# Strassen's seven products in the MLP's second projection, weight sums on GpSimd

## The chip, the cores and the metric

The program runs on one core of a Trainium2 chip. The metric is the device time of one execution in microseconds (us). Every figure of a trace is from one profiled execution, in which the core's engines are recorded: TensorE (PE; its weight loads PEld), VectorE (DVE), ScalarE (ACT), GpSimd (POOL) and SyncE (SP), which issues the weight loads.

## The reference

Two transformer layers follow each other on 256 tokens of width 2048, all in float32. The change lies in the first layer's MLP:

```python
def squared_relu_mlp(h, w1, w2):
    return jnp.square(jax.nn.relu(h @ w1)) @ w2

# first layer, after the token mixing:
h = rmsnorm(x, norm_mlp[l])
x = x + squared_relu_mlp(h, w_mlp_in[l], w_mlp_out[l])
return rmsnorm(x, norm_final)      # the second layer's input
```

`w_mlp_in` is 2048 x 8192, `w_mlp_out` 8192 x 2048. The second layer modulates its input with `mod = silu(c) @ w_ada + b_ada`, and the kernel works out this product (adaLN, 2048 x 6144) beside the MLP on VectorE.

## The kernel before

**Float32 from rounded halves.** TensorE multiplies values that are rounded to a shorter form (fp32r). Each operand is therefore kept as two: hi, the rounded value, and lo, the rest. A product is hi x hi + hi x lo + lo x hi, three matmuls.

**Weights by subs.** Weights come in steps of 256 rows by 512 columns, called subs here. SP loads a sub into `raw` (a ring of 8 buffers), ScalarE rounds it into `w_hi` (L1158), VectorE subtracts and writes `w_lo` (L1442), TensorE multiplies. `w_hi` and `w_lo` have 4 buffers, so ScalarE's w_hi of sub s waits until TensorE has finished sub s - 4 (semaphore `used`). SP may load a buffer of `raw` again once w_lo of its last sub is written (`lo_ready`).

**The order.** Each engine runs one list of instructions, in order. `walk` writes it: at every slot s of a phase, the work on sub s + 3 (`AHEAD`) for ScalarE and VectorE, and then the stages that the table `STAGES` puts at slot s. An instruction that waits holds up all that stands behind it on its engine.

**The MLP (phase P2).** It runs in four quarters, each over 2048 of the 8192 hidden columns. A quarter has 64 subs:

- Slots 0 to 31, first projection: four blocks of 512 hidden columns, 8 subs each. TensorE multiplies a weight tile with hi and lo of the activations side by side (`gemm_pair`, 512 and 256 columns). At a block's end, `up` adds the halves (ScalarE copies one, VectorE adds and forms the squared ReLU into `hid`), and `hid0` to `hid3` make the hi half on ScalarE and the lo half on VectorE (L1716). The result lies in `x_pair`, 16 chunks of 128 rows.
- Slots 32 to 63, second projection: four blocks of 512 output columns, 8 subs each; the weights are 256 hidden rows by 512 columns. Per sub, `gemm` does 2 chunks x 2 token halves x 3 products = 12 matmuls of 512 columns, into two banks of PSUM. At a block's end `down0` to `down3` add the bank onto the residual `x` (VectorE), multiply by the final norm's gain into `x_nf` (VectorE), and square both with accumulation (ScalarE). These sums are used behind the last quarter alone, but are formed in all four.

**The adaLN.** 32 half-rows (768 columns) a quarter are multiplied and added onto `acc` by VectorE (L1455), at the slots listed in `ADA_OPS`; SP loads the rows (768 KB) at the steps in `ADA_LOADS`, once `ada_free` says that the buffer is free. `ada_fold` folds the sums near the quarter's end.

**GpSimd** does small things in the MLP: one power per quarter (L1949). Its large operations stand in phase P4 of the second layer, behind `br_p` (L1970 to L1974).

Of the kernel before, what the change touches and what calls it, by code (L numbers as in the profile page):

```python
# [253 lines left out]
stage("P2", 34, "mlp_rms", D=3)  # L254
for _n in range(4):
    if _n == 3:
        stage("P2", 58, "ada_fold", D=2)
    if _n < 3:
        stage("P2", 39 + 8 * _n, f"down{_n}", A=4, D=4)
stage("P2", SPLIT_AT, "down3_0", P=1, A=2, D=2)  # L260
stage("P2", SPLIT_AT, "fs0", D=2, G=1)
stage("P2", MLP_SUBS - 2, "down3_1", D=2)
stage("P2", MLP_SUBS - 1, "down3_sq", A=2)
# [85 lines left out]
def program(nc, t, out):  # L349
# [4 lines left out]
    with ctx:  # L354
# [185 lines left out]
        def walk(eng, main, stages, ahead, first, unrolled=(), peeled=()):  # L540
# [1472 lines left out]
```

## Time and profile before

| | us |
|---|---|
| median of 3 runs | 1687.34 (1686.97 to 1687.84) |
| span of the profiled execution, first to last instruction | 1685.6 |
| median less that span | 1.7 |
| TensorE busy in the span | 1676.8 |
| one quarter of the MLP, first / second projection | 88.76 / 87.07 |

The profiled execution's time is known by its span; the 1.7 us lie around it. The page gives busy time per engine; a stretch gives the same between two moments; the waits name which instruction waited for which; the order of time shows start, duration and what an engine did. Where several equal instructions stand in one row, its duration reaches from the first's start to the last's end. A matmul's duration (0.39 us for 512 columns) overlaps the next one's, so their spacing is read from a stretch and a count. An instruction of VectorE or ScalarE in such a row may begin up to 0.1 us before the one ahead has ended.

### The profile page before, as it was taken

How to read it: one execution, taken by the hardware profiler on the slowest of the kernel's cores; microseconds unless marked ns; L12 is line 12 of the kernel's file. 1: busy time of each engine (PE TensorE's matmuls, PEld its weight loads, DVE VectorE, ACT ScalarE, POOL GpSimd, SP SyncE). 2: the span in 40 equal slices, each digit the busy share in tenths (PEclk: the TensorE clock that was granted, in tenths of full speed). 3: DMA queues.
4: the chain of work that ended last, by engine and by line, in shares of the span. 5: the costliest groups of instructions: out<-in, count | busy, mean ns of one | idle time of the engine just before them, and what ended most of it. 6: DMA issues, size and time to landing. Idle time of an engine off the chain costs nothing.

```text
span 1685.6 us, 25429 instructions
## 1 busy us (share of the span) xinstructions
PE 1676.8 (99%) x9373; PEld 1453.1 (86%) x9373; DVE 1121.0 (67%) x1143; ACT 822.0 (49%) x1084; POOL 56.3 (3%) x63
## 2 busy tenths in 40 slices
...
GB/s 299 220 136 116 188 138 173 163 206 267 261 257 262 271 277 278 252 233 277 267 265 258 267 254 259 209 243 159 169 169 176 193 189 191 179 195 173 195 205 88
DMA packets 171643, 361.47 MB, mean 214 GB/s; under 512 B 10971, under 2 KB 17435, under 8 KB 171296
## 3 DMA queue, kind: packets, MB, share of 16 engines
...
## 4 chain that ended last, share of the span: by engine, by line
PE 98%; DVE 1%; issue 1%; ACT 0%; POOLq 0%; POOL 0%; ACTq 0%; DVEq 0%
PE G L745 31%; PE S L745 13%; PE S L759 12%; PE G L759 12%; PE G L726 10%; PE G L762 6%; PE S L762 6%; PE S L707 2%; PE G L732 1%; PE S L1124 0%; PE S L1104 0%; PE S L1117 0%; PE S L778 0%; DVE window_sums L1816 0%; PE S L993 0%
## 5 line engine op out<-in xcount | busy, mean ns | idle before, releaser
L1442 DVE TENSOR_TENSOR w_lo<-raw,w_hi 128x1024 fp32r<-128x1024 f32 (+2 forms) x574 | 704.4, 1245 | 414.9 <-ACT w_hi L1158 414.1
L1158 ACT ACTIVATE w_hi<-raw 128x1024 fp32r<-128x1024 f32 (+2 forms) x575 | 589.5, 1045 | 522.3 <-PE G L745 130.7
L745 PE MATMUL G<-w_hi,X_pair 128*128 128x512 f32 (+2 forms) x1472 | 450.0, 384 | 0.1
L745 PEld LDWEIGHTS G<-w_hi,X_pair 128*128 128x128 f32 x1472 | 272.5, 188 | 56.2 <-issue 3.7
L745 PE MATMUL G<-w_lo,X_pair 128*128 128x512 f32 (+2 forms) x736 | 280.0, 380 | 0.0
L759 PE MATMUL S<-Y_pair,w_hi 128*128 128x512 f32 x768 | 267.0, 390 | 0.0
L759 PE MATMUL G<-Y_pair,w_hi 128*128 128x512 f32 x768 | 266.8, 390 | 0.0
L762 PE MATMUL G<-Y_pair,w_lo 128*128 128x256 f32 x768 | 216.6, 282 | 0.0
L762 PE MATMUL S<-Y_pair,w_lo 128*128 128x256 f32 x768 | 216.6, 282 | 0.0
L726 PE MATMUL G<-Y_pair,w_hi 128*128 128x256 f32 x1088 | 196.2, 283 | 1.1 <-DVE Y_pair L1558 0.9
L759 PEld LDWEIGHTS S<-Y_pair,w_hi 128*128 128x128 f32 x768 | 144.1, 188 | 30.3
L759 PEld LDWEIGHTS G<-Y_pair,w_hi 128*128 128x128 f32 x768 | 144.1, 188 | 30.2
L726 PEld LDWEIGHTS G<-Y_pair,w_hi 128*128 128x128 f32 x1088 | 166.3, 188 | 3.7 <-issue 1.9
L745 PEld LDWEIGHTS G<-w_lo,X_pair 128*128 128x128 f32 x736 | 138.4, 188 | 25.8 <-issue 0.5
L745 PE MATMUL S<-w_hi,X_pair 128*128 128x512 f32 x512 | 158.3, 389 | 0.0
L726 PE MATMUL G<-Y_pair,w_lo 128*128 128x256 f32 x544 | 151.7, 279 | 0.0
L762 PEld LDWEIGHTS S<-Y_pair,w_lo 128*128 128x128 f32 x768 | 145.1, 189 | 0.2
L762 PEld LDWEIGHTS G<-Y_pair,w_lo 128*128 128x128 f32 x768 | 145.2, 189 | 0.0
L1455 DVE SCALAR_TENSOR_TENSOR ada_acc<-ada_w,c_silu,ada_acc 128x768 f32<-128x768 f32 x120 | 121.5, 1012 | 0.0
L745 PEld LDWEIGHTS S<-w_hi,X_pair 128*128 128x128 f32 x512 | 96.1, 188 | 20.0
L726 PEld LDWEIGHTS G<-Y_pair,w_lo 128*128 128x128 f32 x544 | 102.2, 188 | 0.0
L745 PE MATMUL S<-w_lo,X_pair 128*128 128x512 f32 x256 | 99.6, 389 | 0.0
...
## 6 DMA issues: line engine op xcount, KB each, us to landing
raw<-in_w_in SPq DMA_DIRECT2D x143, 512.0 KB, 4.4
raw<-in_w_mlp_in SPq DMA_DIRECT2D x128, 512.0 KB, 5.4
raw<-in_w_mlp_out SPq DMA_DIRECT2D x128, 512.0 KB, 6.7
...
raw<-in_w_out SPq DMA_DIRECT2D x64, 512.0 KB, 4.5
raw<-in_w_merge SPq DMA_DIRECT2D x64, 512.0 KB, 4.2
raw<-in_w_branch_attn SPq DMA_DIRECT2D x16, 512.0 KB, 4.1
raw<-in_w_branch_pool SPq DMA_DIRECT2D x16, 512.0 KB, 6.0
```

Source lines behind the costliest of these rows:

```text
L707: return nc.tensor.transpose(out_, in_, ident)
L726: ins = nc.tensor.matmul(G[:, bank, j // 2, TOK * (j % 2):TOK * (j % 2 + 1)], w[:, s % SPLIT, c, cut], a[:, c0 + c, :], start=first and c ...
L732: ins = nc.tensor.matmul(G[:, bank, 1, TOK * tt:TOK * (tt + 1)], a[:, c0 + c, P * tt:P * (tt + 1)], w[:, s % SPLIT, c, P * turned:NW], sta ...
L745: ins = nc.tensor.matmul(token_bank(bank, tt)[:, 0:n], a[:, c0 + c, tok], w[:, s % SPLIT, c, 0:n], start=first and c == 0 and k == 0, stop ...
L759: nc.tensor.matmul(bank, w_hi[:, s % SPLIT, c, cut], both[:, c0 + c, :, :].rearrange("p a q -> p (a q)"), start=first and c == 0, stop=Fal ...
L762: ins = nc.tensor.matmul(bank[:, 0:TOK], w_lo[:, s % SPLIT, c, cut], both[:, c0 + c, 0, :], start=False, stop=last and c == SUB - 1, skip_ ...
L1158: nc.scalar.activation(w_hi[:, s % SPLIT, :, 0:n], raw[:, k, :, 0:n], ACT.Copy).then_inc(hi_ready, 1)
L1442: nc.vector.tensor_tensor(w_lo[:, s % SPLIT, :, 0:n], raw[:, k, :, 0:n], w_hi[:, s % SPLIT, :, 0:n], ALU.subtract).then_inc(lo_ready, 1)
L1455: nc.vector.scalar_tensor_tensor(a, w, cs[:, v:v + 1], a, ALU.mult, ALU.add).then_inc(ada_free, 1)
```

## The change

In a quarter, the first 1024 output columns of the second projection are computed in two sets instead of 16 subs. A set covers 8 chunks (1024 hidden rows, four subs' rows, called row groups 0 to 3) by the 1024 columns. Row groups 0 and 1 are done by Strassen's form of the block product with seven multiplications in Winograd's variant, on blocks of 128 tokens x 256 hidden rows and 256 rows x 512 columns; row groups 2 and 3 as before. With activations A (token half, row group) and weights B (row group, column half):

- GpSimd forms S1 = A21 + A22, S2 = S1 - A11, S3 = A11 - A21, S4 = A12 - S2 (`sum_x`) and T1 = B12 - B11, T2 = B22 - T1, T3 = B22 - B12 (in place of B12), T4 = B21 - T2 (`sum_w`, 128 x 1024 each).
- TensorE forms P1 = A11 B11, P2 = A12 B21, P3 = S4 B22, P4 = A22 T4, P5 = S1 T1, P6 = S2 T2, P7 = S3 T3. Each is a "V" sub of 2 chunks x 3 products = 6 matmuls. The "N" subs are the plain ones of row groups 2 and 3. A set has 11 subs: V1 N1A V3 N1B V2 V5 N0A V6 V7 N0B V4.
- The eight banks of PSUM collect over both sets of a quarter. VectorE (and ScalarE once) then combine them onto `x` in the stages mixA to mixG.

A quarter so has 70 subs, 64 of them with loaded weights. Set 0 stands at subs 32 to 42, set 1 at 43 to 53, the third and fourth column block at 54 to 61 and 62 to 69. Besides this:

- The lo halves of the hidden activations move from VectorE to GpSimd (`split_x`), which also forms those of the S sums (`split_x_sum`, 128 x 512); ScalarE forms the hi halves of the S sums (`sum_hi`).
- `ADA_OPS` and `ADA_LOADS` have new places: no adaLN multiplication at slots 39 to 55, seven at 56 to 62.
- The multiplications and squares for the final norm are done in the last quarter only (`norm_sums`), behind slots 58, 60, 61, 66 and 69.
- `mlp_rms` moves to slot 3. SP's part of the MLP is written out for all four quarters. From sub 60 on, the four buffers of w_hi and w_lo are counted two further, so that sub 60 takes the buffer of sub 58.

The core of the diff:

```diff
-SPLIT_AT = 60
+SPLIT_AT = 66
...
+ADA_OPS = [0, 1, 2, 4, 5, 6, 9, 10, 12, 13, 14, 17, 18, 20, 21, 22, 25, 26, 27, 28, 29, 30, 33, 35, 38,
+           56, 57, 58, 59, 60, 61, 62]
...
+V1, N1A, V3, N1B, V2, V5, N0A, V6, V7, N0B, V4 = range(SET_SUBS)
+SET_FROM = {V1: 0, N1A: 1, V3: 3, N1B: 2, V2: 6, N0A: 4, V7: 5, N0B: 7}
+SET_SUM = {V5: 0, V6: 1, V4: 0}
...
+NORM_SUMS = {("P2", 58): "sums0", ("P2", 60): "sums1", ("P2", 61): "sums2", ("P2", SPLIT_AT): "sums3_0",
+             ("P2", MLP_SUBS - 1): "sums3_1"}
...
+stage("P2", 3, "mlp_rms", D=3)
 for _j in range(4):
     stage("P2", 8 * _j + 7, f"up{_j}", A=1, D=2)
-    stage("P2", 8 * _j + 8, f"hid{_j}", A=1, D=1)
...
+    stage("P2", 8 * _j + 8, f"hid{_j}", A=1, G=1)
+    if _j % 2 == 0:
+        stage("P2", 8 * _j + 11, f"sum_hi{_j // 2}", A=1)
+_set = UP + SET_SUBS
+stage("P2", _set + V1, "mixA", A=1)
+stage("P2", _set + N1B, "mixB", D=2)
+stage("P2", _set + V6, "mixC", D=2)
+stage("P2", _set + V7, "mixD", D=2)
+stage("P2", _set + V4, "mixE", D=2)
+stage("P2", UP + MIXED, "mixF", D=2)
+stage("P2", UP + MIXED + 1, "mixG", D=2)
+stage("P2", UP + MIXED + 7, "down2", D=2)
+stage("P2", 64, "ada_fold", D=2)
...
+            def mixed(s, loop, i, j):
...
+                for c in range(SUB):
+                    if k in NORMAL:
+                        p, banks = NORMAL[k]
+                        ch = 8 * g + SUB * p + c
+                        for tt in range(NT):
+                            tok = slice(P * tt, P * (tt + 1))
+                            ins = product(banks[tt], x_hi[:, ch, tok], x_lo[:, ch, tok], c)
...
+                    else:
+                        m = {V5: 0, V6: 1, V7: 2, V3: 3}[k]
+                        ins = product(PRODUCT[k], x_sum_hi(g, m)[:, c, :], x_sum_lo(g, m)[:, c, :], c)
...
-                    dve.wait_ge(act_side, done("A", name, i))
-                    nc.vector.tensor_tensor(x_lo[:, 4 * b:4 * b + 4, :], chunked(hid), x_hi[:, 4 * b:4 * b + 4, :],
-                                            ALU.subtract).then_inc(dve_side, 1)
...
+            def sum_w(g, i, ks):
...
+                for k in ks:
+                    if k == 1:
+                        landed(0)
+                        landed(5)
+                        if g:
+                            pool.wait_ge(lo_ready, count(at2 + UP + V4, loop, 1))
+                        nc.gpsimd.tensor_tensor(t0, b12, b11, ALU.subtract).then_inc(w_sum_made, 1)
+                    elif k == 2:
+                        landed(3)
+                        made(1)
+                        nc.gpsimd.tensor_tensor(t1, b22, t0, ALU.subtract).then_inc(w_sum_made, 1)
+                    elif k == 3:
+                        made(1)
+                        nc.gpsimd.tensor_tensor(b12, b22, b12, ALU.subtract).then_inc(w_sum_made, 1)
+                    else:
+                        landed(6)
+                        made(3)
+                        pool.wait_ge(lo_ready, count(at2 + set_at + V5, loop, 1))
+                        nc.gpsimd.tensor_tensor(t0, b21, t1, ALU.subtract).then_inc(w_sum_made, 1)
...
             with pool.Fori(0, QUARTERS) as i:
-                pool.wait_ge(dve_side, done("D", "fs0", i))
-                nc.gpsimd.tensor_tensor(stat[:, 88:89], stat[:, 88:89], half[:, 0:1], ALU.pow).then_inc(pool_side, 1)
+                sum_x(0, i)
+                split_x(0, i)
+                split_x_sum(0, i)
+                split_x(1, i)
+                pool.wait_ge(x_sum_split, i * 4 + 2)
+                sum_x(1, i)
+                split_x(2, i)
+                split_x_sum(1, i)
+                pool.wait_ge(x_sum_split, i * 4 + 4)
+                sum_w(0, i, (1, 2, 3))
+                split_x(3, i)
+                sum_w(0, i, (4,))
+                sum_w(1, i, (1, 2, 3, 4))
```

GpSimd's list, a quarter of the MLP before (a loop over the quarters):

```order
L1947 UNCONDITIONAL_BRANCH
L1947 ISA
L1949 TENSOR_TENSOR stat<-stat,minus_half 128x1
L1947 REGISTER_ALU
L1947 COMPARE_AND_BRANCH
```

And now, from the x_lo of the third block (`X_pair<-hid,X_pair`) to the third weight sum of set 0; `w_sum` holds T1 and T2, `raw<-raw` is T3:

```order
L2144 TENSOR_TENSOR X_pair<-hid,X_pair 128x4x256
L2161 REGISTER_ALU
L2164 TENSOR_TENSOR s_lo_100<-x_sum,s_hi 128x512
L2164 TENSOR_TENSOR s_lo_101<-x_sum,s_hi 128x512
L2209 REGISTER_ALU
L2175 ISA
L2186 TENSOR_TENSOR w_sum<-raw 128x1024
L2190 TENSOR_TENSOR w_sum<-raw,w_sum 128x1024
L2193 TENSOR_TENSOR raw<-raw 128x1024
```

GpSimd had one operation of one column a quarter; now 24 operations stand there, of which these are a part.

VectorE's list behind the last `up` of a quarter (`up3`, the first two rows) before, in the last quarter's copy:

```order
L1708 TENSOR_TENSOR x_nf<-G,x_nf 128x1024
L1711 SCALAR_TENSOR_TENSOR hid<-x_nf 128x1024
L1442 TENSOR_TENSOR w_lo<-raw,w_hi 128x1024
L1455 SCALAR_TENSOR_TENSOR ada_acc<-ada_w,c_silu,ada_acc 128x768
L1716 TENSOR_TENSOR X_pair<-hid,X_pair 128x4x256
L1442 TENSOR_TENSOR w_lo<-raw,w_hi 128x1024 x2
```

And now, down to the first combining (mixB, the last row):

```order
L1857 TENSOR_TENSOR x_nf<-G,x_nf 128x1024
L1862 SCALAR_TENSOR_TENSOR hid<-x_nf 128x1024
L1591 TENSOR_TENSOR w_lo<-raw,w_hi 128x1024 x2
L1604 SCALAR_TENSOR_TENSOR ada_acc<-ada_w,c_silu,ada_acc 128x768
L1591 TENSOR_TENSOR w_lo<-w_sum,w_hi 128x1024
L1591 TENSOR_TENSOR w_lo<-raw,w_hi 128x1024
L1604 SCALAR_TENSOR_TENSOR ada_acc<-ada_w,c_silu,ada_acc 128x768
L1591 TENSOR_TENSOR w_lo<-w_sum,w_hi 128x1024
L1591 TENSOR_TENSOR w_lo<-raw,w_hi 128x1024 x2
...
L1591 TENSOR_TENSOR w_lo<-w_sum,w_hi 128x1024
L1591 TENSOR_TENSOR w_lo<-raw,w_hi 128x1024
L1872 SCALAR_TENSOR_TENSOR x_res<-S,stat,x_res 128x512 x2
```

The x_lo subtraction has gone from VectorE's list; w_lo now also reads the weight sums that GpSimd writes (`w_sum`), and mixB stands between the w_lo of sub 49 and sub 50.

VectorE's list near the end of the last quarter, before, from an accumulation to `ada_fold` (the last two rows); the multiplications by the final norm's gain are `x_nf<-x_res,norm_f`:

```order
L1455 SCALAR_TENSOR_TENSOR ada_acc<-ada_w,c_silu,ada_acc 128x768
L1749 SCALAR_TENSOR_TENSOR x_res<-G,stat,x_res 128x512 x2
L1755 TENSOR_TENSOR x_nf<-x_res,norm_f 128x512 x2
L1442 TENSOR_TENSOR w_lo<-raw,w_hi 128x1024 x3
L1729 STREAM_TRANSPOSE ada_acc_T<-ada_acc 128x1536
L1732 TENSOR_REDUCE ada_sum<-ada_acc_T 128x48
```

And now, from slot 58's accumulation to w_lo of sub 65:

```order
L1604 SCALAR_TENSOR_TENSOR ada_acc<-ada_w,c_silu,ada_acc 128x768
L2070 TENSOR_TENSOR x_nf<-x_res,norm_f 128x512 x2
L1591 TENSOR_TENSOR w_lo<-raw,w_hi 128x1024
L1604 SCALAR_TENSOR_TENSOR ada_acc<-ada_w,c_silu,ada_acc 128x768
L1591 TENSOR_TENSOR w_lo<-raw,w_hi 128x1024
L1604 SCALAR_TENSOR_TENSOR ada_acc<-ada_w,c_silu,ada_acc 128x768
L2070 TENSOR_TENSOR x_nf<-x_res,norm_f 128x512 x2
L1591 TENSOR_TENSOR w_lo<-raw,w_hi 128x1024
L1604 SCALAR_TENSOR_TENSOR ada_acc<-ada_w,c_silu,ada_acc 128x768
L1931 SCALAR_TENSOR_TENSOR x_res<-G,stat,x_res 128x512 x2
L2070 TENSOR_TENSOR x_nf<-x_res,norm_f 128x512 x2
L1591 TENSOR_TENSOR w_lo<-raw,w_hi 128x1024
```

Three pairs of multiplications now stand within four slots, each behind an accumulation; before, the pairs of one quarter stood eight subs apart.

## Rows read from the trace of the kernel before

**Rows 1.** The page's first part: busy us, share of the span, instructions.

```profile
PE 1676.8 (99%) x9373; PEld 1453.1 (86%) x9373; DVE 1121.0 (67%) x1143; ACT 822.0 (49%) x1084; POOL 56.3 (3%) x63
```

**Rows 2.** Stretches of one MLP quarter: first projection, second projection.

```profile
core 0: us, PE busy (x) PEld busy (x) DVE busy (x) ACT busy (x) POOL busy (x), PEclk, DMA share, GB/s
...
559.86:648.62 88.76, 88.76 (x513) 78.67 (x512) 68.00 (x63) 40.45 (x42) 0.00 (x0) 1.00 0.81 277
648.62:735.69 87.07, 87.07 (x386) 72.08 (x385) 66.01 (x69) 43.93 (x62) 0.55 (x1) 1.00 0.71 249
```

**Rows 3.** TensorE's waits, whole program: total us, times, longest.

```profile
PE S L1139 <- ACT diag L1410: 1.5, 1, 1.5
PE S L778 <- DVE soft L1884: 1.5, 1, 1.5
```

**Rows 4.** GpSimd in order of time behind the first br_p.

```profile
start us, us, engine line op out<-in xcount [idle before <-releaser]
1394.97 3.31 POOL L1970 TENSOR_TENSOR sig<-sig 128x1024 f32<-128x1024 f32 x1 [150.92 <-DVE sig L1853]
1398.48 1.79 POOL L1972 CAST M_hi<-sig 128x1024 f32 x1 [0.19 <-POOL sig L1970]
1400.43 3.18 POOL L1974 TENSOR_TENSOR M_lo<-sig,M_hi 128x1024 f32 x1 [0.17 <-POOL M_hi L1972]
```

**Rows 5.** Line 1442 (w_lo), all instructions: ns, least/median/most.

```profile
L1442 DVE TENSOR_TENSOR w_lo<-raw,w_hi x574: 684/1225/3439, 11.3 to 1668.3; 128x1024 fp32r<-128x1024 f32 x186, 128x512 fp32r<-128x512 f32 x3, 128x544 fp32r<-128x544 f32 x3
```

**Rows 6.** VectorE in the same stretch; rows overlap, each from its own window.

```profile
1394.80 11.04 DVE L1442 TENSOR_TENSOR w_lo<-raw,w_hi 128x1024 fp32r<-128x1024 f32 x5
...
1395.94 3.43 DVE L1442 TENSOR_TENSOR w_lo<-raw,w_hi 128x1024 fp32r<-128x1024 f32 x1
...
1395.94 5.41 DVE L1442 TENSOR_TENSOR w_lo<-raw,w_hi 128x1024 fp32r<-128x1024 f32 x2
...
1399.29 5.42 DVE L1442 TENSOR_TENSOR w_lo<-raw,w_hi 128x1024 fp32r<-128x1024 f32 x2
```

**Rows 7.** VectorE in the MLP, in order of time.

```profile
649.88 1.23 DVE L1708 TENSOR_TENSOR x_nf<-G,x_nf 128x1024 f32<-128x1024 f32 x1 [1.52 <-ACT x_nf L1341]
...
652.29 1.22 DVE L1442 TENSOR_TENSOR w_lo<-raw,w_hi 128x1024 fp32r<-128x1024 f32 x1
...
714.56 1.40 DVE L1749 SCALAR_TENSOR_TENSOR x_res<-G,stat,x_res 128x512 f32<-128x512 f32 x2
...
719.03 3.50 DVE L1442 TENSOR_TENSOR w_lo<-raw,w_hi 128x1024 fp32r<-128x1024 f32 x3 [1.87 <-ACT w_hi L1158]
722.44 1.77 DVE L1729 STREAM_TRANSPOSE ada_acc_T<-ada_acc 128x1536 f32<-128x1536 f32 x1
...
726.03 2.35 DVE L1442 TENSOR_TENSOR w_lo<-raw,w_hi 128x1024 fp32r<-128x1024 f32 x2
...
941.16 1.01 DVE L1455 SCALAR_TENSOR_TENSOR ada_acc<-ada_w,c_silu,ada_acc 128x768 f32<-128x768 f32 x1
942.09 1.22 DVE L1442 TENSOR_TENSOR w_lo<-raw,w_hi 128x1024 fp32r<-128x1024 f32 x1
```

**Rows 8.** ScalarE in the MLP's last quarter, in order of time.

```profile
1068.39 0.61 ACT L1369 ACTIVATE x_nf<-x_nf 128x512 f32<-128x512 f32 x1
...
1069.01 0.61 ACT L1369 ACTIVATE x_nf<-x_nf 128x512 f32<-128x512 f32 x1
...
1069.62 2.94 ACT L1158 ACTIVATE w_hi<-raw 128x1024 fp32r<-128x1024 f32 x3
```

**Rows 9.** DMA issues of the second projection: KB each, median us to landing.

```profile
raw<-in_w_mlp_out SPq DMA_DIRECT2D x128, 512.0 KB, 6.7
```

**Rows 10.** The program's last stretch, columns as in rows 2.

```profile
1680.00:1685.60 5.60, 1.13 (x2) 0.30 (x2) 2.08 (x3) 0.92 (x2) 0.00 (x0) 0.72 0.52 187
```

More of the change, by code:

```diff
@@ L250 @@
         stage("P1", _s + 2, f"out_sq{_n}", A=2)
+stage("P2", 3, "mlp_rms", D=3)
 for _j in range(4):
     stage("P2", 8 * _j + 7, f"up{_j}", A=1, D=2)
-    stage("P2", 8 * _j + 8, f"hid{_j}", A=1, D=1)
[L254 to L263, printed above, removed]
+    stage("P2", 8 * _j + 8, f"hid{_j}", A=1, G=1)
[11 more added lines that the diff above has]
+stage("P2", 64, "ada_fold", D=2)
+stage("P2", SPLIT_AT, "down3_0", P=1, D=1)
+stage("P2", MLP_SUBS - 2, "down3_1", D=1)
 stage("P3", -1, "mod", P=1, D=1)
@@ L538, in enter, with walk @@
                     eng.wait_ge(SIDE[e], n if turn is None else turn * TURN[phase][e] + n)
[L540 removed]
+        def walk(eng, main, stages, ahead, first, unrolled=(), peeled=(), sums=None, spared=0):
             for phase, (at0, n, turns) in PHASE.items():
@@ L750, in gemm, with product @@
                 return ins
+            def mixed(s, loop, i, j):
+                g, k = divmod(j, SET_SUBS)
+                if k == V1:
+                    pe.wait_ge(pool_side, done("G", f"hid{2 * g}", i))
+                if k == N1A:
+                    pe.wait_ge(pool_side, done("G", f"hid{2 * g + 1}", i))
+                if k == V3:
+                    pe.wait_ge(x_sum_split, 4 * i + 2 * g + 2)
+                pe.wait_ge(lo_ready, count(s, loop, 1))
+                ws = split_of(s, loop)
+                def product(bank, a_hi, a_lo, c):
+                    for m, (a, w) in enumerate(((a_hi, w_hi), (a_hi, w_lo), (a_lo, w_hi))):
+                        ins = nc.tensor.matmul(PROD[bank], a, w[:, ws, c, :],
+                                               start=g == 0 and k == OPENS[bank] and c == 0 and m == 0,
+                                               stop=g == 1 and k == CLOSES[bank] and c == SUB - 1 and m == 2)
+                    return ins
+                for c in range(SUB):
[5 more added lines that the diff above has]
+                            ins = product(banks[tt], x_hi[:, ch, tok], x_lo[:, ch, tok], c)
+                    elif k in (V1, V2, V4):
+                        ch = 8 * g + (0 if k == V1 else SUB) + c
+                        tok = slice(P, TOK) if k == V4 else slice(0, P)
+                        ins = product(PRODUCT[k], x_hi[:, ch, tok], x_lo[:, ch, tok], c)
+                    else:
+                        m = {V5: 0, V6: 1, V7: 2, V3: 3}[k]
+                        ins = product(PRODUCT[k], x_sum_hi(g, m)[:, c, :], x_sum_lo(g, m)[:, c, :], c)
+                ins.then_inc(used, 1)
             def gemm_pair(s, loop, slot, lhs, c0, banks, first, last):
@@ L1154, in main @@
                     return
-                act.wait_ge(raw_in[k], v if loop is None else loop[0] * (16 * loop[1] // RAW) + v)
+                r = raw_of(s, loop)
+                g, k = set_sub(s, loop)
+                if k in SUMS_MADE:
+                    act.wait_ge(w_sum_made, loop[0] * 8 + 4 * g + SUMS_MADE[k])
+                else:
+                    act.wait_ge(raw_in[r % RAW], raw_count(r, loop))
                 if s >= SPLIT:
-                    act.wait_ge(used, count(s, loop, 1 - SPLIT))
-                nc.scalar.activation(w_hi[:, s % SPLIT, :, 0:n], raw[:, k, :, 0:n], ACT.Copy).then_inc(hi_ready, 1)
+                    here = s - PHASE["P2"][0] - SKIP_AT if in_mlp(loop) else -1
+                    act.wait_ge(used, count(s, loop, 1 - (2 if here in (0, 1) else 6 if here in (2, 3) else SPLIT)))
+                nc.scalar.activation(w_hi[:, split_of(s, loop), :, 0:n], source(s, loop)[:, :, 0:n], ACT.Copy).then_inc(hi_ready, 1)
             def halves(name, dst, chunks, i=None, gain=None):
```

300 lines of the change are left out of this document (226 added, 74 removed).

## The prediction

> **What bounds the kernel now.** I read the busy times first, then the MLP stage by stretches, then what TensorE waits for, and last how VectorE fares where GpSimd works beside it. TensorE is busy 1676.8 of 1685.6 us and VectorE 1121.0 [rows 1], so TensorE sets the time, but an average says nothing of one stage. In a quarter of the MLP TensorE is busy all 88.76 us of the first projection and all 87.07 us of the second, at granted clock 1.00, VectorE 68.0 and 66.0 [rows 2]. The longest waits of TensorE are 1.5 us at the program's ends; none lies in the MLP [rows 3]. VectorE's w_lo halves are thus in time there, with some 20 us of spare time per stretch. GpSimd works 56.3 us in the whole program [rows 1], none of it of size in the MLP. So two things decide: how many matmuls go, and whether VectorE stays in time.
>
> **What it removes.** A weight step ("sub") of the second projection is 12 matmuls of 512 columns; 32 subs are 384 in 87.07 us [rows 2], 0.2267 us each, 2.72 us a sub. A set is now seven V subs of 6 matmuls (1.36 us) and four N subs of 12: 90 in place of 96. Two sets a quarter and four quarters: 48 matmuls, 10.9 us. A sub of the first projection takes 88.76/32 = 2.77 us.
>
> **What it adds.** Six more subs a quarter to split (ScalarE w_hi, VectorE w_lo), the combining (mixA to mixG), and on GpSimd, per quarter, 8 two-input sums of 256 columns, 4 of 512 and 12 of 1024 (eight weight sums, and the four x_lo that leave VectorE). VectorE's own work hardly grows: six w_lo at 1.23 and eight more 512-wide operations at some 0.7 (measured below) come in, four x_lo at 1.22 and, in three quarters of four, eight multiplications of the same width go: +13 against -10 us.
>
> What GpSimd costs VectorE is to be read where both work: behind a br_p stage. GpSimd's sum runs from 1394.97 to 1398.28 [rows 4]. A w_lo, 1.225 us at the median and 3.439 at most [rows 5], was already running at 1394.80; the next starts at 1395.94, takes 3.43 and ends 1.09 behind the GpSimd sum. The third ends at 1401.35, 1.08 behind the cast's end at 1400.27, the fourth at 1404.71, 1.10 behind the next sum's end at 1403.61. Five w_lo took 11.04 us [rows 6] in place of 1.23 + 4 x 1.14 = 5.8. They take turns: a two-input GpSimd operation of 1024 columns keeps VectorE out for 2.25 us (from the end of the first w_lo, 1396.03, to 1398.28; from 1401.35 to 1403.61: 2.26). TensorE did not wait there, because its subs lasted 2.77 us and VectorE had little else.
>
> **The sets, where VectorE has no room.** Count VectorE from the end of sub 29 (the third last of the first projection; GpSimd's first weight sums wait for weights that land about there) to the start of sub 49 (N0A of set 1), which needs all w_lo up to 49:
> - 17 w_lo (subs 33 to 49) at a spacing of 1.14, which is (3.50 - 1.23)/2 [rows 7]: 19.4
> - four adaLN accumulations (30, 33, 35, 38) at 0.93, the step from 941.16 to 942.09: 3.7
> - up3, two operations from 649.88 to 652.29: 2.4
> - mixB, two at 0.66 to 0.74 (1.40 for two): 1.4
> - GpSimd, nine operations of 1024 columns (three sums of set 0, x_lo of the fourth block, the fourth sum, four of set 1) at 2.25: 20.3
>
> That is 47.2. It starts 1.1 late, when ScalarE has made w_hi, and stands still 1.1 more while the fourth x_hi holds up ScalarE's next w_hi: 49.4. TensorE's time for the same stretch is two subs of 2.77, 90 matmuls of set 0, and four V and two N subs: 5.5 + 20.4 + 10.9 = 36.8. So TensorE falls 12.6 us behind, in pieces. That each GpSimd operation is paid in full rests on VectorE being late all through; with a w_lo always queued that holds. Behind it GpSimd is idle and VectorE catches up.
>
> **The quarter's end.** The accumulations that were cleared out of the sets now stand at 56 to 62. From the end of sub 58 (sub 60 now takes the buffer that 58 used) to w_lo 68: 1.2 to start, nine w_lo 10.3, six accumulations 5.6, two of down2 1.4, ada_fold 3.6 (722.44 to 726.03): 22.1, against seven subs and two halves, 21.8. About 0.5 late with the handovers.
>
> **The last quarter.** The norm's squares and multiplications now stand there alone, in three lots behind slots 58, 60 and 61. ScalarE does them in order ahead of later w_hi, and each lot's second two squares wait for VectorE's multiplications, which stand behind a w_lo and an accumulation. Squares come every 0.62 us, w_hi every 0.94 [rows 8]. From the end of sub 59 (0): w_hi 61, two squares; VectorE's w_lo 61, accumulation and first multiplication end at 3.9; squares to 5.15; w_hi 62 and 63, two squares to 8.3; VectorE's two w_lo, two accumulations and a multiplication to 11.1; squares to 12.35; w_hi 64 and w_lo 64 to 14.7, where TensorE wanted it at 10.9: 3.8 late. The third lot needs sub 61's result added (16.2) and its products: squares to 18.7, w_lo 65 at 21.0 against 17.4: 3.6. Then w_lo 66 and 67 and ada_fold stand ahead of w_lo 68, 28.8 against 26.5: 2.3. In all 9.7, 9.2 more than a normal end.
>
> **The rest, at nothing.** GpSimd's other work, beside the first projection, keeps VectorE out for up to 3 x 2.25 + 4 x 1.13 + 8 x 0.56 = 15.8 us (512 and 256 columns in proportion to 2.25). VectorE's own load stays at 68.0 there, four more accumulations in and three x_lo out, and 20.8 of the 88.76 us are spare [rows 2]; what that cover doesn't hide adds to the 12.6. The adaLN loads' new places: each load queues on SP's queue behind ada_free and holds back the next weight load by at most one slot, and the raw ring is eight deep against 6.7 us to landing [rows 9]. Set 1's loads that wait for a weight sum have eight subs of time. SP's loop written out, the moved mlp_rms and the PSUM banks release nothing later than TensorE asks. The stage behind the MLP starts on the same last products. Each could cost or give 1 us.
>
> **Sum.** Against the profiled span of 1685.6: 4 x (12.6 + 0.5 - 2.7) + 9.2 = +50.8, 1736.4. The median lies 1.7 above that span, so 1738.
>
> **A rule against this change.** Rows 4 to 6 show only w_lo kept out, a two-input subtraction; no accumulation (a scalar_tensor_tensor with two tensors in SBUF) met a long GpSimd operation. The Trainium skill, SBUF — State Buffer, section "SBUF: two separate sides", says that GpSimd and VectorE share a pair of ports that one instruction holds whole, and that any VectorE operation with two SBUF inputs needs it. The trace agrees for w_lo (3.43 us in place of 1.23), and no run here shows the accumulation. By that rule the forecast stands; if only subtractions wait, it is the second rival.
>
> **The rivals.**
> - *No collision in the MLP, and no lateness in the last quarter*: the 48 matmuls count whole: 1687.3 - 10.9 = 1676.4. It needs every GpSimd operation to fall into VectorE's idle time; it is decided in the sets, at whether VectorE gets its 17 w_lo, accumulations, up3 and mixB (26.9 us) into 36.8 us, which by itself it does. Against it: the four places behind br_p where they took turns. 5%.
> - *Only subtractions take turns*: accumulations, up3 and mixB (7.5 us) run under GpSimd's holds. 12.6 becomes 5.1, and 4 x (5.1 + 0.5 - 2.7) + 9.2 = +20.8: 1708. Nothing in the trace speaks against it. 15%.
> - *No collision, but the last quarter late*: 4 x (0.5 - 2.7) + 9.2 = +0.4: 1687.7. 4%.
> - *More than the sum*: a third of the 15.8 us beside the first projection isn't covered, 4 x 5 = 20: 1758. Or the clock falls. The granted clock was 0.72 in 1680.00 to 1685.60, with TensorE busy 1.13 us [rows 10], a loss of 0.28 x 5.6 = 1.6 us; one or two such dips a quarter are 6 to 13: 1744 to 1751. Both: up to 1771. 14%. The Trainium skill, TensorE: Matmul & The Clock Gate, Part 1, says that the array's clock falls to half after idleness; rows 10 agree in kind.
> - *The forecast*, 1715 to 1745: 62%.
>
> **How the numbers follow.** Likeliest 1738. The range for 8 in 10 leaves out the two rivals without collision below and the worst of the last above: 1702 to 1765. What a measurement of this kernel can tell from no change is about 0.2%, 3.4 us. Faster: 5%. Same: 4%. Slower: 91%.
>
> **What would show it.** In the changed profile: TensorE's waits in the MLP put down to w_lo, about 13 us a quarter between the end of the first projection and the middle of set 1, and about 9 more near the end of the last quarter; w_lo of about 3.4 us and accumulations of about 3.2 us beside GpSimd's weight sums, those at 3.3; the second projection with 372 matmuls a quarter, 0.2267 us apart where none waits. Wrong if w_lo stay at 1.2 us beside weight sums, if accumulations do (then 1708), if GpSimd's sums take longer than 3.4 us, or if the granted clock in the sets leaves 1.00.

## The result, and the profile after

The changed kernel takes 1742.16 us (median of 4 runs, 1742.03 to 1744.12) against 1687.15 of the kernel before: a ratio of 1.033, 95% interval 1.0318 to 1.0343, 55.0 us slower. The forecast was 1738, range 1702 to 1765. The profiled spans are 1740.2 and 1685.6, 54.6 apart; the terms below are of these. Line numbers here are the changed kernel's, in which w_lo is L1591, the accumulation L1604, x_lo L2144 and the weight sums L2186 to L2198.

The page first: busy times, and the chain that ended last, by engine.

```profile
PE 1687.6 (97%) x9325; PEld 1447.8 (83%) x9325; DVE 1245.0 (72%) x1153; ACT 826.0 (47%) x1024; POOL 273.6 (16%) x156
...
PE 80%; DVE 11%; issue 7%; ACT 2%; DVEq 0%; ACTq 0%; POOLq 0%; POOL 0%
```

There are 48 matmuls less (9325 for 9373 [rows 1]), VectorE has 124 us more, and 11% of the chain now runs over VectorE. The stretches say where. Columns as in [rows 2]: a first projection (571.20), the two sets of each of the four quarters, and the blocks behind them (713.43 and 1087.99).

```profile
473.45:526.18 52.73, 44.77 (x181) 34.28 (x181) 50.85 (x36) 24.58 (x26) 23.30 (x8) 0.97 0.60 201
571.20:660.92 89.72, 88.73 (x512) 78.40 (x511) 77.19 (x62) 41.85 (x42) 31.35 (x17) 1.00 0.78 268
660.92:713.43 52.51, 44.69 (x180) 34.27 (x180) 50.81 (x36) 24.58 (x26) 23.48 (x8) 0.97 0.60 201
713.43:758.48 45.05, 44.21 (x193) 36.21 (x194) 35.77 (x35) 16.61 (x16) 0.00 (x0) 1.00 0.76 258
848.20:900.71 52.51, 45.17 (x180) 34.68 (x181) 50.81 (x36) 24.58 (x26) 23.20 (x8) 0.93 0.61 201
1035.64:1087.99 52.35, 45.28 (x181) 34.78 (x181) 50.74 (x36) 24.41 (x24) 23.38 (x8) 0.93 0.61 202
1087.99:1142.60 54.61, 47.65 (x193) 37.77 (x193) 40.30 (x44) 25.05 (x44) 0.57 (x1) 0.94 0.57 183
```

Half of the second projection took 43.54 before (87.07 [rows 2]). The sets take 52.35 to 52.73, 9.0 more, although they hold 12 matmuls less; without a wait they take 41.2 (the last run below). The first projection is 1.0 longer, the blocks 1.4 (45.05 for 43.70) and in the last quarter 10.9. The blocks' stretch before:

```profile
692.15:735.85 43.70, 43.70 (x194) 36.19 (x193) 32.37 (x34) 22.84 (x36) 0.55 (x1) 1.00 0.66 225
```

TensorE's waits in the changed kernel put a name to it: total us, times, longest.

```profile
PE S L872 <- DVE w_lo L1591: 29.6, 16, 4.7
PE G L851 <- DVE w_lo L1591: 9.5, 6, 3.4
PE G L872 <- DVE w_lo L1591: 4.4, 11, 0.9
```

L872 is the sets, L851 the blocks behind them. Before, TensorE was busy all through the quarter of [rows 2], and its waits for w_lo in the whole program came to 0.2 us. GpSimd at the start of set 0 (three sums), in it (the fourth) and at the fourth sum of set 1, second quarter (start, duration, what):

```profile
657.15 2.55 POOL L2186 TENSOR_TENSOR w_sum<-raw 128x1024 f32<-128x1024 f32 x1 [1.74 <-DMA raw<-in_w_mlp_out]
659.84 3.19 POOL L2190 TENSOR_TENSOR w_sum<-raw,w_sum 128x1024 f32<-128x1024 f32 x1
662.98 3.06 POOL L2193 TENSOR_TENSOR raw<-raw 128x1024 f32<-128x1024 f32 x1
...
678.67 3.33 POOL L2198 TENSOR_TENSOR w_sum<-raw,w_sum 128x1024 f32<-128x1024 f32 x1 [3.23 <-DVE w_lo L1591]
...
701.79 3.31 POOL L2198 TENSOR_TENSOR w_sum<-raw,w_sum 128x1024 f32<-128x1024 f32 x1 [2.30 <-DVE w_lo L1591]
```

VectorE beside it. By the order of its list the w_lo at 654.17, 657.34 and 663.76 are of subs 31, 32 and 33, and the one at 701.63 is of sub 49; TensorE starts sub 32 at 660.92 and sub 33 at 667.26, right behind them.

```profile
654.17 2.32 DVE L1591 TENSOR_TENSOR w_lo<-raw,w_hi 128x1024 fp32r<-128x1024 f32 x1
...
657.34 3.43 DVE L1591 TENSOR_TENSOR w_lo<-raw,w_hi 128x1024 fp32r<-128x1024 f32 x1
660.70 3.14 DVE L1604 SCALAR_TENSOR_TENSOR ada_acc<-ada_w,c_silu,ada_acc 128x768 f32<-128x768 f32 x1
663.76 3.35 DVE L1591 TENSOR_TENSOR w_lo<-raw,w_hi 128x1024 fp32r<-128x1024 f32 x1
667.04 1.01 DVE L1604 SCALAR_TENSOR_TENSOR ada_acc<-ada_w,c_silu,ada_acc 128x768 f32<-128x768 f32 x1
...
673.93 2.60 DVE L1591 TENSOR_TENSOR w_lo<-raw,w_hi 128x1024 fp32r<-128x1024 f32 x1 [1.12 <-ACT w_hi L1308]
...
679.65 3.16 DVE L1604 SCALAR_TENSOR_TENSOR ada_acc<-ada_w,c_silu,ada_acc 128x768 f32<-128x768 f32 x1
...
690.93 9.64 DVE L1591 TENSOR_TENSOR w_lo<-raw,w_hi 128x1024 fp32r<-128x1024 f32 x3 [0.38 <-ACT w_hi L1308]
...
701.63 1.21 DVE L1591 TENSOR_TENSOR w_lo<-raw,w_hi 128x1024 fp32r<-128x1024 f32 x1
702.77 1.40 DVE L1872 SCALAR_TENSOR_TENSOR x_res<-S,stat,x_res 128x512 f32<-128x512 f32 x2
704.09 2.10 DVE L1591 TENSOR_TENSOR w_lo<-w_sum,w_hi 128x1024 fp32r<-128x1024 f32 x1
```

A w_lo starts at 657.34 and ends at 660.77, 1.07 behind the sum that ended at 659.70; the accumulation behind it ends at 663.84, 0.81 behind the next sum's end at 663.03; the next w_lo ends 1.07 behind the third. They take turns, as in [rows 4 to 6], and the accumulation too: 3.14 and 3.16 us beside a sum, 1.01 without. TensorE meanwhile:

```profile
667.26 0.47 PE L872 MATMUL S<-w_hi,X_pair 128*128 128x512 f32 x1 [4.72 <-DVE w_lo L1591]
...
667.80 1.03 PE L872 MATMUL S<-w_hi,X_pair 128*128 128x512 f32 x2
...
676.67 0.47 PE L872 MATMUL G<-w_hi,X_pair 128*128 128x512 f32 x1 [0.68 <-DVE w_lo L1591]
```

It waits 4.72 us, then works at the lower clock, 1.2 in place of 2.4 GHz (two matmuls in 1.03 to 1.05 us, a spacing of 0.42 in place of 0.23), until 671.2, and at 676.67 waits for w_lo again.

### The profile page after: what moved, and what is told of

Same layout as the page of the kernel before. It is cut to its first block, busy times and chain, and to the rows that moved or that the text cites. A ratio compares the mean times of both kernels' runs of the same rounds, so it can differ in the third digit from the quotient of the medians.

```text
span 1740.2 us, 24496 instructions
## 1 busy us (share of the span) xinstructions
PE 1687.6 (97%) x9325; PEld 1447.8 (83%) x9325; DVE 1245.0 (72%) x1153; ACT 826.0 (47%) x1024; POOL 273.6 (16%) x156
## 4 chain that ended last, share of the span: by engine, by line
PE 80%; DVE 11%; issue 7%; ACT 2%; DVEq 0%; ACTq 0%; POOLq 0%; POOL 0%
PE G L851 27%; PE S L900 12%; PE G L832 10%; PE G L900 8%; PE S L903 6%; DVE w_lo L1591 5%; PE G L903 4%; DVE ada_acc L1604 3%; PE S L851 3%; PE G L872 2%; PE S L813 1%; ACT w_hi L1308 1%; PE S L872 1%; PE G L838 1%; DVE x_nf L1857 0%
## 5 line engine op out<-in xcount | busy, mean ns | idle before, releaser
L1591 DVE TENSOR_TENSOR w_lo<-raw,w_hi 128x1024 fp32r<-128x1024 f32 (+2 forms) x574 | 769.4, 1358 | 355.2 <-ACT w_hi L1308 354.0
L851 PE MATMUL G<-w_hi,X_pair 128*128 128x512 f32 (+2 forms) x1472 | 454.3, 386 | 9.9 <-DVE w_lo L1591 9.5
L851 PEld LDWEIGHTS G<-w_hi,X_pair 128*128 128x128 f32 x1472 | 274.0, 189 | 71.2 <-DVE w_lo L1591 9.8
L851 PE MATMUL G<-w_lo,X_pair 128*128 128x512 f32 (+2 forms) x736 | 281.3, 382 | 0.0
L1604 DVE SCALAR_TENSOR_TENSOR ada_acc<-ada_w,c_silu,ada_acc 128x768 f32<-128x768 f32 x120 | 167.5, 1396 | 0.0
L851 PEld LDWEIGHTS G<-w_lo,X_pair 128*128 128x128 f32 x736 | 139.2, 189 | 25.3 <-issue 0.5
L872 PE MATMUL S<-w_hi,X_pair 128*128 128x512 f32 x160 | 59.4, 435 | 25.8 <-DVE w_lo L1591 25.8
L2153 POOL TENSOR_TENSOR x_sum<-hid 128x256 f32<-128x256 f32 x8 | 12.6, 1573 | 378.6 <-DVE hid L1862 378.6
L872 PE MATMUL G<-w_hi,X_pair 128*128 128x512 f32 x192 | 64.0, 394 | 3.0 <-DVE w_lo L1591 3.0
```

Source lines behind the costliest of these rows:

```text
L851: ins = nc.tensor.matmul(token_bank(bank, tt)[:, 0:n], a[:, c0 + c, tok], w[:, split_of(s, loop), c, 0:n], start=first and c == 0 and k == ...
L872: ins = nc.tensor.matmul(PROD[bank], a, w[:, ws, c, :], start=g == 0 and k == OPENS[bank] and c == 0 and m == 0, stop=g == 1 and k == CLOS ...
L1591: nc.vector.tensor_tensor(w_lo[:, ws, :, 0:n], source(s, loop)[:, :, 0:n], w_hi[:, ws, :, 0:n], ALU.subtract).then_inc(lo_ready, 1)
L1604: nc.vector.scalar_tensor_tensor(a, w, cs[:, v:v + 1], a, ALU.mult, ALU.add).then_inc(ada_free, 1)
L2153: nc.gpsimd.tensor_tensor(s1, a21, a22, ALU.add).then_inc(x_sum_made, 1)
```

## Experiments

The median of before was 1687.1 to 1687.5 beside all of them. Intervals are 95%.

### GpSimd's weight sums without inputs

```diff
-nc.gpsimd.tensor_tensor(t0, b12, b11, ALU.subtract)
+nc.gpsimd.memset(t0, 0.0)
...
```

The other three sums of a set likewise, and GpSimd's loop over the quarters is written out.

> The changed kernel, but GpSimd's eight weight sums of a quarter are fills with zero (one output, no input), so T1 to T4 are left out of the computation; every wait, ScalarE and VectorE instruction stays. Theory (a two-input GpSimd operation keeps VectorE out for 2.25 us): 8 x 2.25 = 18.0 of the 49.4 us of VectorE's stretch go, 31.4 are left against TensorE's 36.8, so the sets' lateness goes whole, 4 x 12.6 = 50: 1692 us. If a fill keeps VectorE out as well, for 1 us each, 39.4 are left, 2.6 late: 1702. Rival (VectorE has too much work of its own in the sets, or the sets wait on the sums' order and not on the port): 1735 or more. W_lo beside the fills 1.2 us by the theory, 3.4 by the rival.

1701.93 us, ratio 1.0092 (1.0075 to 1.0108): 40.2 of the 55.0 us are gone. GpSimd, the first of the three fills at set 0's start (the other two take 0.96 as well), and VectorE beside the fills and, in the last row, later:

```profile
647.16 0.96 POOL L2186 MEMSET w_sum<- 128x1024 f32 x1 [1.65 <-DMA raw<-in_w_mlp_out]
```

```profile
647.44 1.21 DVE L1591 TENSOR_TENSOR w_lo<-raw,w_hi 128x1024 fp32r<-128x1024 f32 x1
648.58 1.00 DVE L1604 SCALAR_TENSOR_TENSOR ada_acc<-ada_w,c_silu,ada_acc 128x768 f32<-128x768 f32 x1
...
657.53 2.59 DVE L1591 TENSOR_TENSOR w_lo<-raw,w_hi 128x1024 fp32r<-128x1024 f32 x1 [1.12 <-ACT w_hi L1308]
```

A fill takes 0.96 us and keeps nobody out: w_lo 1.21, accumulation 1.00. What fell out is the reading of two inputs. The time is that of the expectation's second branch, 1702, but not by its cause, which was fills that hold. The sets of the second quarter:

```profile
649.87:693.85 43.98, 41.93 (x183) 33.65 (x182) 37.41 (x35) 25.48 (x25) 7.35 (x7) 1.00 0.74 256
```

43.98 at full clock is still 2.8 above 41.2. The 10 us between 1692 and 1702 lie there: TensorE waits for the w_lo of subs 35 to 37 (0.94, 0.77 and 0.35 us). That of sub 35 stands behind up3 and accumulations in VectorE's list. That of sub 36 (657.53) waited 1.12 us for ScalarE's w_hi and then took 2.59 us beside GpSimd's x_lo of the fourth block, the one operation with two inputs that the fills left in the sets' stretch. By the sum over the whole stretch VectorE had room (31.4 of 36.8), but the room comes after these subs.

### The weight sums on VectorE

```diff
 def main(s, loop, slot, phase=None, i=None, local=None):     # VectorE
...
+    g, k = set_sub(s, loop)
+    sum_w(g, loop[0] if loop else None, SUMS_AT.get(k, ()))   # {3: T1, 5: T2, 6: T3, 8: T4}
...
-sum_w(0, i, (1, 2, 3))                                        # GpSimd
```

> The changed kernel with the eight weight sums of a quarter on VectorE, in its own list, at 1.14 us each; x_lo and the activation sums stay on GpSimd. Theory: each sum costs VectorE 1.14 in place of 2.25, 8 x 1.11 = 8.9 us less a quarter, the lateness falls from 12.6 to 3.7, 1742.2 - 35.5 = 1707 us. Rival (VectorE is short of time by its own work): eight more operations of 1.14 us make each quarter 9.1 us longer, 1779 us.

1714.08 us, ratio 1.0161 (1.0144 to 1.0177). The sign is the theory's: the same eight sums on the engine that was late make the kernel 28 us faster. The size is 28 of the 35.5: a sum on GpSimd costs 0.88 us more than on VectorE, not 1.11. Against the run with fills, 12.2 us / 32, a sum costs VectorE itself only 0.4 us in time: most of it falls into pauses.

### Four accumulations out of the sets

```diff
+ADA_OPS = [0, 1, 2, 3, 4, 5, 6, 8, 9, 10, 11, 12, 13, 14, 17, 18, 19, 20, 21, 22, 25, 26, 27, 28, 29, 56, 57, 58, 59, 60, 61, 62]
+ADA_LOADS = [1, 3, 12, 14, 16, 19, 21, 23, 25, 29, 31, 33, 37, 39, 60, 62]
```

> The changed kernel with the four adaLN accumulations of slots 30, 33, 35 and 38 moved into the first projection (slots 3, 8, 11 and 19), the loads with them. Theory (VectorE is late all through the sets, so everything in its list there is paid in full): 4 x 0.93 = 3.7 us a quarter, 14.9 in all, 1727 us; if the first projection has no room for them, less. Rival (the accumulations lie in pauses of VectorE): within 2 us of 1742.

1732.35 us, ratio 1.0263 (1.0246 to 1.028): 9.8 of 14.9. First projection and sets, second quarter:

```profile
568.50:661.71 93.21, 89.38 (x513) 78.49 (x512) 83.70 (x66) 42.75 (x42) 35.28 (x18) 1.00 0.83 281
661.71:708.90 47.19, 45.09 (x180) 34.82 (x180) 44.54 (x32) 23.54 (x24) 20.09 (x7) 0.93 0.54 178
```

TensorE at the border between them, and an accumulation ahead of it:

```profile
661.71 0.64 PE L871 MATMUL S<-w_hi,X_pair 128*128 128x512 f32 x1 [3.43 <-DVE w_lo L1590]
```

```profile
655.11 3.16 DVE L1603 SCALAR_TENSOR_TENSOR ada_acc<-ada_w,c_silu,ada_acc 128x768 f32<-128x768 f32 x1
```

The sets give back 5.3, more than the 3.7 of the four accumulations, but the first projection is 3.5 longer (93.21 for 89.72). Most of that is TensorE's wait at its end for the w_lo of sub 32, 3.43 in place of 0.99. GpSimd's first weight sum starts here 4.0 us before TensorE has done the first projection's last sub, in place of 2.8, so that an accumulation ahead of this w_lo is kept out as well (3.16 at 655.11). Part of the lateness has moved to an earlier sub; whether the first projection had room for four more accumulations, this run doesn't tell.

### The norm's lots at other slots

```diff
-NORM_SUMS = {("P2", 58): "sums0", ("P2", 60): "sums1", ("P2", 61): "sums2",
+NORM_SUMS = {("P2", 55): "sums0", ("P2", 56): "sums1", ("P2", 62): "sums2",
```

> The changed kernel with the final norm's lots of the last quarter at other places: the first two behind slots 55 and 56, where ScalarE waits for sub 58's buffers anyway (7 us a time), the third behind slot 62. Theory: of the last quarter's 9.2 us extra, the first lot's 3.8 goes and part of the next two: 4 to 7 us, 1736 to 1738. Rival (the last quarter is late through something else, as TensorE's clock there, 0.94): within 1 us of 1742.

1737.82 us, ratio 1.0305 (1.0288 to 1.0322): 4.3 us less, within the theory's 4 to 7. The last blocks:

```profile
1088.03:1137.66 49.63, 46.13 (x193) 37.01 (x193) 40.20 (x44) 25.07 (x44) 0.57 (x1) 0.97 0.60 201
```

They take 49.63 in place of 54.61. TensorE waits twice there, 1.99 and 1.52 us, in place of three times (6.96 in all), and the mean clock is 0.97 in place of 0.94.

### The kernel before, with GpSimd's nine operations alone

```diff
 with pool.Fori(0, QUARTERS) as i:
+    pool.wait_ge(lo_ready, count(PHASE["P2"][0], (i, MLP_SUBS), 33))
+    for k in range(9):
+        pool.wait_ge(spare_made, i * 9 + k + 1)
+        nc.gpsimd.tensor_tensor(spare, norm_f[:, 0:1024], norm_f[:, 1024:], ALU.subtract).then_inc(spare_made, 1)
```

> The kernel before, without Strassen, and on GpSimd nine two-input operations of 128 x 1024 a quarter, back to back from the second projection's first subs on; they read the norm's gain, write a buffer that nothing reads, and nothing waits for them. Theory (the port alone does it): nine of 3.3 us take 30 us, in which VectorE gets 9 turns of about 1.1 us, 10 us, where its list for these 11 subs holds 11 w_lo (12.5), six accumulations (5.6), up3 (2.4) and the fourth x_lo (1.2), 21.7: up to 11.7 us late a quarter, less what the four buffers even out; 9 to 11 a quarter, 1723 to 1731 us. Rival (VectorE's 21 us of spare time in the second projection cover it, and the changed kernel is late by its short subs and its own longer list): within 4 us of 1687.

1735.6 us, ratio 1.0285 (1.027 to 1.03): 48.5 us, 12.1 a quarter, with no edit to any other engine's list. GpSimd, second quarter:

```profile
655.67 28.44 POOL L1955 TENSOR_TENSOR spare<-norm_f 128x1024 f32<-128x1024 f32 x9 [84.87 <-DVE w_lo L1444]
```

VectorE beside it (L1444 w_lo, L1457 accumulation, L1710 up3's first operation):

```profile
659.08 3.17 DVE L1457 SCALAR_TENSOR_TENSOR ada_acc<-ada_w,c_silu,ada_acc 128x768 f32<-128x768 f32 x1
662.17 3.42 DVE L1444 TENSOR_TENSOR w_lo<-raw,w_hi 128x1024 fp32r<-128x1024 f32 x1
665.51 1.21 DVE L1710 TENSOR_TENSOR x_nf<-G,x_nf 128x1024 f32<-128x1024 f32 x1
```

TensorE at sub 36:

```profile
682.04 0.77 PE L747 MATMUL S<-w_hi,X_pair 128*128 128x512 f32 x1 [5.25 <-DVE w_lo L1444]
```

Nine operations take 28.44 us. Of VectorE's operations with two inputs in SBUF, those that stand a whole GpSimd operation out take 3.1 to 3.4, x_lo too (3.37 at 675.24); two that are kept out for a part only take 2.1 and 2.2. Expected were 9 to 11 a quarter. TensorE starts sub 32 at 661.30 and would reach sub 36 at 661.30 + 4 x 2.72 = 672.2; it starts it at 682.04, 9.9 late, within what was expected and 1.8 under the 11.7 that the count gave at most. The rest is the clock. Behind the wait of 5.25 us sub 36 runs at the lower level, 12 matmuls in 5.2 us in place of 2.7, and no wait for w_lo follows that would cover this. So GpSimd's operations make TensorE late with nothing of Strassen in the kernel; that the total comes near the changed kernel's is by way of the clock.

### All moves together, and the sums back on GpSimd

The diff, shortened:

```diff
+SUMS_AT = {3: (1,), 5: (2,), 6: (3,), 8: (4,)}                # weight sums, VectorE
+ADA_OPS = [0, 1, 2, 3, 4, 5, 6, 8, 9, 10, 11, 12, 13, 14, 17, 18, 19, 20, 21, 22, 25, 26, 27, 54, 55, 56, 57, 58, 59, 60, 61, 62]
+ADA_LOADS = [1, 3, 12, 14, 16, 19, 21, 23, 25, 29, 31, 33, 37, 59, 61, 63]
+NORM_ACT = {55: x0, 56: n0, 60: x1 n1, 63: x2 n2}   # ScalarE: squares of x (x), of the products (n)
+NORM_DVE = {55: m0 m1, 62: m2}                      # VectorE: the products; lot 1 in a buffer of its own
-stage("P2", 64, "ada_fold", D=2)
+stage("P2", 63, "ada_turn", D=1); stage("P2", 65, "ada_fold", D=1)
+# up3 at slot 32 (was 31), hid3 at 40 (was 32)
```

> The changed kernel with all that paid: weight sums on VectorE, the accumulations of the sets' front at other places (23 in the first projection, none from slot 28 to 53, nine at 54 to 62), the fourth block's up one slot later and its x_hi and x_lo behind slot 40, ada_fold in two halves (63, 65), and the norm's lots cut into squares and multiplications that stand where ScalarE waits anyway, with a buffer more. Theory: VectorE's list in the sets' stretch is 19.4 w_lo + 9.1 sums + 2.4 up3 + 1.4 mixB + 2.25 for x_lo = 34.6 against 36.8, so no lateness of the budget is left; 1687.1 - 10.9 for the 48 matmuls, plus 0 to 1.5 a quarter for waits inside the stretch: 1676 to 1682, 1680 us. Rival (subs of 1.36 us are too short for four buffers whatever VectorE does): as the kernel with the sums on VectorE alone, 1700 or more.

> The same as the run with all moves, but the eight weight sums stay on GpSimd (all four of a set ahead of the fourth x_lo). Theory: 8 x 1.11 = 8.9 us of VectorE's time a quarter more than there; 34.6 becomes 43.5 against 36.8, 6.7 late a quarter, 27 in all: 1707 us. Rival (with the lists cleared VectorE has room for the holds): within 5 us of the run with all moves.

1691.6 us, ratio 1.0025 (1.0014 to 1.0036), and with the sums on GpSimd 1719.27, 1.0192 (1.0177 to 1.0207). The difference, 27.7, is the expected 27; both times lie 12 above the expected 1680 and 1707. Sets and blocks of the second quarter, and the last blocks, with the sums on VectorE:

```profile
649.94:691.22 41.28, 41.28 (x183) 33.93 (x182) 40.32 (x38) 25.53 (x26) 2.50 (x1) 1.00 0.62 205
691.22:736.90 45.68, 44.30 (x194) 35.82 (x193) 37.36 (x38) 16.73 (x17) 0.00 (x0) 1.00 0.82 271
1042.87:1091.80 48.93, 45.14 (x194) 35.35 (x192) 41.66 (x46) 24.86 (x44) 0.57 (x1) 1.00 0.66 219
```

Subs of 1.36 us are not too short: the sets take 41.28 at full clock. The 11.6 us over 1680 lie behind them, 45.68 and 48.93 in place of 43.70. VectorE in the last blocks:

```profile
1071.09 1.02 DVE L1647 SCALAR_TENSOR_TENSOR ada_acc<-ada_w,c_silu,ada_acc 128x768 f32<-128x768 f32 x1 [2.53 <-DMA ada_w<-in_w_ada]
```

Nine accumulations in nine slots outran their loads, of which the last three were also put later (59, 61, 63): one stands 2.53 us for `ada_w`, and w_lo queues behind it. TensorE waits 1.01 us for that w_lo at 1074.61.

### Eight accumulations at the end, their loads earlier

Against the run with all moves (the expectation names the last two loads; the one at 59 went to 38, and eight others one slot earlier):

```diff
+ADA_OPS = [0, 1, 2, 3, 4, 5, 6, 7, 8, 9, 10, 11, 12, 13, 14, 17, 18, 19, 20, 21, 22, 25, 26, 27, 54, 55, 56, 57, 59, 60, 61, 62]
+ADA_LOADS = [1, 3, 12, 14, 16, 18, 20, 22, 24, 28, 30, 32, 36, 38, 60, 62]
```

> The run with all moves, with eight accumulations in place of nine at the quarter's end (slots 54 to 57 and 59 to 62, slot 7 takes the ninth) and their last two adaLN loads one weight load earlier. There an accumulation waited 1.27 us for its load in a normal quarter and 2.53 in the last, and VectorE's late w_lo made the last two blocks 45.7 to 46.4 us long in place of 43.7, and 48.9 in the last quarter. Theory (the list is now held by that load alone): the blocks fall to 44 in three quarters and to 46 in the last, 1691.6 - 3 x 1.9 - 2.9 = 1683 us, faster than before. Rival (the nine accumulations are too many, or DMA is short all through): one accumulation less gives 0.93 a quarter, 1688 us.

1684.34 us, ratio to before 0.9984 (0.9975 to 0.9993): faster than both kernels, by 0.16% and 3.3%. First projection, sets and blocks of the second quarter, and the last blocks:

```profile
559.50:649.26 89.76, 89.13 (x513) 78.52 (x512) 81.14 (x67) 40.66 (x40) 28.04 (x15) 1.00 0.87 288
649.26:690.46 41.20, 41.20 (x183) 33.75 (x182) 40.34 (x38) 25.50 (x25) 2.50 (x1) 1.00 0.64 214
690.46:734.10 43.64, 43.64 (x194) 36.07 (x193) 36.37 (x36) 16.65 (x16) 0.00 (x0) 1.00 0.77 265
1039.43:1084.93 45.50, 44.35 (x194) 35.65 (x193) 40.72 (x45) 24.93 (x44) 0.57 (x1) 1.00 0.69 220
```

The blocks are at 43.64, no longer than before, and none of their accumulations waits for its load any more. Two things were changed at once, one accumulation less at the end and earlier loads; only the time tells them apart (1683 expected by the theory, 1688 by the rival). 1.0 is now lost in this quarter's first projection, which carries 24 accumulations, and 1.8 in the last quarter's blocks. Of the 10.9 us that the products save, some 3 arrive.

## Why the prediction was right, point by point

- **The 48 matmuls.** Right: 9325 in place of 9373, and where nothing waits the sets take 41.2 for 43.54, 2.3 a quarter of the 2.7.
- **The sets, 12.6 late.** Right in size and in cause: 1.0 at the end of the first projection and 52.51 - 41.2 = 11.3 in the sets, 12.3 a quarter. As waits for w_lo it shows as 8.5 a quarter (29.6 + 4.4 in four), not the 13 that were to be seen; most of the rest is TensorE's busy time, 44.69 for 41.20, in which the matmuls at the lower clock count. That the count came so close is partly luck: two errors in it cancel.
  - Too much: the count ends at w_lo 49, but the ninth GpSimd operation (701.79) and mixB (702.77) hold up only what stands behind it (3.65 us), and the eight others kept VectorE out for 16.2 us by its rows, not 18.0 (the time above 1.21 for a w_lo, 1.01 for an accumulation and 3.5 for three w_lo in a row: 2.2, 2.1, 2.1, 1.4, 2.2 and 6.2).
  - Too little: at the end of sub 29 (654.39, two subs of 2.77 before TensorE ran out of work at 659.93) VectorE was not 1.1 us behind but 5.0, the weight sums' holds not counted: the rest of w_lo 31, w_lo 32 and two accumulations stood ahead of w_lo 33 (663.76).
  - "Paid in full" was wrong for the single hold: without the eight holds of the weight sums 9.5 a quarter went and 2.8 stayed, where by the working nothing would stay. Part of a hold lies in pauses or over mixB, which ran at 1.40 for two beside a sum (702.77). And a sum over twenty subs doesn't see that VectorE is late in the first ones, by its own list, by a wait for ScalarE and by the hold of the fourth x_lo.
- **Accumulations wait as well.** Shown: 3.14 to 3.17 us beside GpSimd's operations, 1.01 without, in the changed kernel and in the one before with GpSimd busy. The rival of 1708 fell on these rows, and the two without a collision with them. The Trainium skill, SBUF — State Buffer, section "SBUF: two separate sides", names as blocked any VectorE operation with two SBUF inputs, and that only against a GpSimd operation that reads SBUF. Both halves agree here, the second by the fills (w_lo 1.21 beside them).
- **The quarter's end, 0.5.** Mis-sized: 1.35. The place was right: TensorE waits 0.84 us at 749.97 for sub 68's w_lo, behind `ada_fold`. The other 0.5 is not put down to anything.
- **The last quarter, 9.7.** 10.9. TensorE's waits there:

```profile
1112.28 0.47 PE L851 MATMUL G<-w_hi,X_pair 128*128 128x512 f32 x1 [2.18 <-DVE w_lo L1591]
...
1119.36 0.50 PE L851 MATMUL G<-w_hi,X_pair 128*128 128x512 f32 x1 [1.36 <-DVE w_lo L1591]
...
1125.80 0.79 PE L851 MATMUL G<-w_hi,X_pair 128*128 128x512 f32 x1 [3.42 <-DVE w_lo L1591]
```

  They are at subs 62, 64 and 65. Predicted were 3.8 up to sub 64 (2.18 + 1.36 = 3.54) and 3.6 at 65 (3.42), and 2.3 at sub 68, which isn't there. In its place the clock fell: 0.94 over 54.61 us is 3.3, mostly from 1125.80 to 1132, where matmuls stand 0.42 apart. In the run with the lots at other slots, with 0.97, the wait at sub 68 is there (1.52 at 1129.19). Moving the lots gave 4.3 back.
- **The clock.** The prediction was to be wrong if the granted clock in the sets left 1.00, and it did: 0.97, 0.97, 0.93, 0.93. It cost nothing there. The sets at 0.93 (52.51, 52.35) are no longer than those at 0.97 (52.73, 52.51): the slow matmuls end before the w_lo that TensorE waits for next. The third quarter:

```profile
854.54 0.77 PE L872 MATMUL S<-w_hi,X_pair 128*128 128x512 f32 x1 [4.71 <-DVE w_lo L1591]
...
863.95 0.47 PE L872 MATMUL G<-w_hi,X_pair 128*128 128x512 f32 x1 [0.22 <-DVE w_lo L1591]
```

  The next wait for w_lo ends 9.41 us behind the long one here as in the second quarter (667.26, 676.67); only the wait itself is shorter, 0.22 for 0.68. Where no such wait follows, a fall is paid, as beside GpSimd's nine operations in the kernel before (2.5 in its second quarter). This is read from the rows; no run was made for it alone.
- **The rest, at nothing.** Right: TensorE is busy 88.73 of 89.72 us in the first projection, and the missing 1.0 stands at its end, in the stretch of the 12.6. GpSimd's lo halves of the S sums do keep VectorE out there (the w_lo at 654.17 took 2.32 us) and are a part of the 5.0 that it is behind. The time behind the MLP is 0.5 shorter.
- **The sum.** Predicted +50.8, measured +54.6: 4 x 10.0 for sets and first projections (39.6 predicted), 3 x 1.35 + 10.9 = 15.0 for the quarters' ends (11.2 predicted), -0.4 elsewhere. What was missing is the ends: 2.6 in the first three quarters, of which the fold shows 1.0 and the rest stays open, and 1.2 in the last, where the clock fell.
